# Prefix convolution taps read from PSUM, the gated product on GpSimd, fewer weight casts through scratch

## The edit

In prefix tiles ScalarE no longer copies xa to SBUF: it copies the last three columns into a halo and writes the fourth tap with the bias as before. VectorE's three other taps read PSUM, for two channel blocks in turn; the bank comes free after the last of them. GpSimd makes the tile's first three columns whole from the halo (three small operations for the tile and one for each block). The product of input gate and convolution goes from VectorE to GpSimd in the prefix, with a sigmoid on ScalarE in place of tanh and one half.

Blocks 5 to 9 (gr, sa, sb) are no longer cast into scratch: in the first own tile GpSimd loads them by casting DMA straight into the slots, and SyncE writes the slots back to scratch for the later tiles. The remaining eight copies are all cast in the prefix, 1, 2, 3 and 2 in its tiles (before 0, 2, 3 and 3, and five later). In the last prefix tile GpSimd waits for tile 4's input ahead of the casts, not for tile 5's. Four of the first five blocks are written back after the load of tile 4's input, and tile 5's input is loaded behind the writing back of block 5.

```diff
-PREFIX_CASTS = (0, 2, 3, 3)
+SOFT_FIRST = (5, 6, 7, 8, 9)
+PREFIX_CASTS = (1, 2, 3, 2)
-    CAST_REST = [5, 6, 7, 8, 9, 10, 11, 12, 13, 23, 25, 27, 29]
+    CAST_REST = [10, 11, 12, 13, 23, 25, 27, 29]
...
         if nm == "xa":
-            return "a_xa" if st > NST else "a_tap", n + 1
+            return ("d_cv", conv_done(n)) if st < NST else ("a_tap" if st == NST else "a_xa", n + 1)
...
-            for s in range(3):
-                keep(s)
+            keep(FIRST[0], 0, 16)
             sync.dma_start(out=cb, in_=cb_d).then_inc(sems["l_cb"], 16)
             load_x(4)
             load_rotary(3)
-            keep(3)
-            keep(4)
+            load_rotary(4)
+            for s in range(1, 5):
+                keep(FIRST[s], s, 16)
...
+            keep_upto(w_keeps[0][3])
             load_x(5)
...
+            def tap(st, j, i):
+                k, xc = 2 - i, xc4[j]
+                if i:
+                    q.wait_ge("d_cv", tap_no[st, j, i - 1] + 1)
+                else:
+                    q.wait_ge("a_tap", 4 * st + j + 1)
+                v.scalar_tensor_tensor(out=xc[:, 3 - k:T], in0=psum(("xa", st, j))[:, 0:T - 3 + k],
+                                       scalar=convw[:, j, k:k + 1], in1=xc[:, 3 - k:T], op0=ALU.mult,
+                                       op1=ALU.add).then_inc(sems["d_cv"], 1)
...
             def prefix(st):
-                for j in range(4):
-                    conv(st, j)
+                for j in (0, 2):
+                    for i in range(3):
+                        tap(st, j, i)
+                        tap(st, j + 1, i)
...
-                    for j in range(4):
-                        gated(st, j)
                     rope("k", st, 3)
                     value_decayed(st, 3)
...
+            def gated(st, j):
+                L3 = lru3(st, j)
+                q.wait_ge("a_ti", 4 * st + j + 1)
+                p.tensor_tensor(out=L3, in0=L3, in1=xc4[j], op=ALU.mult).then_inc(sems["p_u"], 1)
...
             def prefix(st):
+                if st > 0:
+                    edges(st)
                 for j in range(4):
+                    if st > 0:
+                        gated_in(st - 1, j)
                     conv_bf16(st, j)
-                if st > 0:
-                    for j in range(4):
-                        gated_in(st - 1, j)
+                for j in range(4):
+                    gated(st, j)
...
-                q.wait_ge(*x_in(st + 2, 0))
-                q.wait_ge(*x_in(st + 2, 7))
+                ahead = min(st + 2, NST)
+                q.wait_ge(*x_in(ahead, 0))
+                q.wait_ge(*x_in(ahead, 7))
```

More of the change, by code:

```diff
@@ L277, in build_nc @@
     xa_ext = [sb(f"xa_ext{j}", [128, T + 3]) for j in range(4)]
+    halo = sb("halo", [128, 2, 4, 5])
+    edge_p = sb("edge_p", [128, 4, 3, 3])
+    edge = sb("edge", [128, 4, 3])
     rl = [sb(f"rl{i}", [128, T]) for i in range(2)]
@@ L350, in build_nc @@
     wibd = sb("wibd", [128, 512], BF16)
-    small = sb("small", [128, 24])
+    small = sb("small", [128, 25])
     nsp, n4sp, n8sp = small[:, 0:4], small[:, 4:8], small[:, 8:12]
@@ L354, in build_nc @@
     sixt, epsc, onec, lnq = small[:, 20:21], small[:, 21:22], small[:, 22:23], small[:, 23:24]
+    fourth = small[:, 24:25]
     PB = [nc.alloc_psum_tensor(f"psP{i}", [128, 512], F32).ap() for i in range(2)]
@@ L538, in build_nc @@
     w_end = {}
+    w_first = {}
+    w_keeps = []
     for pos, (kind, st, i) in enumerate(walk):
@@ L543, in build_nc @@
                 w_order.append(key)
+                w_first[key] = pos
             w_end[key] = (pos, finished(kind, st, i))
@@ L554, in build_nc, with shifted_halo, gated_done @@
             s = min(range(5), key=lambda s: w_end[in_slot[s]][0])
-            name = ("l_s%d" if key[1] in SOFT else "l_w%d") % s
+            once = key[0] == NST and key[1] in SOFT_FIRST
+            soft = key[1] in SOFT or once
+            name = ("l_s%d" if soft else "l_w%d") % s
             w_uses[name] += 1
-            (w_soft if key[1] in SOFT else w_loads).append((key[1], s, in_slot[s], w_end[in_slot[s]]))
+            before = in_slot[s] if in_slot[s][0] == NST and in_slot[s][1] in FIRST + SOFT_FIRST else None
+            (w_soft if soft else w_loads).append((key[1], s, before, w_end[in_slot[s]]))
             w_place[key] = (s, name, 16 * w_uses[name])
+            if once:
+                w_keeps.append((key[1], s, 16 * w_uses[name], w_first[key]))
             in_slot[s] = key
     walk_pos = {step: pos for pos, step in enumerate(walk)}
-    CAST_REST = [5, 6, 7, 8, 9, 10, 11, 12, 13, 23, 25, 27, 29]
-    def conv_done(n):
-        return 3 * (n + 1) if n < 4 * NST + 4 else 12 * NST + 12 + 4 * (n - 4 * NST - 3)
+    CAST_REST = [10, 11, 12, 13, 23, 25, 27, 29]
+    tap_no = {}
+    for st in range(NALL):
+        if st < NST:
+            for j in (0, 2):
+                for t in range(3):
+                    for jj in (j, j + 1):
+                        tap_no[st, jj, t] = len(tap_no)
+        else:
+            for j in range(4):
+                for t in range(3 if st == NST else 4):
+                    tap_no[st, j, t] = len(tap_no)
+    def conv_done(n):
+        return tap_no[n // 4, n % 4, 2 if n < 4 * NST + 4 else 3] + 1
+    def shifted_halo(par):
+        h = halo[:, par]
+        return bass.AP(h.tensor, h.offset, [h.ap[0], (5, 4), (1, 3), (1, 3)])
+    def gated_done(n):
+        return ("p_u", n + 1) if n < 4 * NST else ("d_u", n + 1 - 4 * NST)
     def h1(st):
@@ L631, in _, with keep @@
             load_x(3)
-            def keep(s):
-                q.wait_ge(f"l_s{s}", 16)
-                if s == 0:
+            def keep(b, s, val):
+                q.wait_ge(f"l_s{s}", val)
+                if b == FIRST[0]:
                     q.wait_ge("l_half", 16)
-                sync.dma_start(out=scr[FIRST[s]], in_=wring[:, s, :]).then_inc(sems[f"l_c{FIRST[s]}"], 16)
-            for s in range(3):
-                keep(s)
+                sync.dma_start(out=scr[b], in_=wring[:, s, :]).then_inc(sems[f"l_c{b}"], 16)
+            keep(FIRST[0], 0, 16)
             sync.dma_start(out=cb, in_=cb_d).then_inc(sems["l_cb"], 16)
@@ L643, in _, with keep_upto @@
             load_rotary(3)
-            keep(3)
-            keep(4)
+            load_rotary(4)
+            for s in range(1, 5):
+                keep(FIRST[s], s, 16)
+            keeps = list(w_keeps)
+            def keep_upto(pos):
+                while keeps and keeps[0][3] <= pos:
+                    b, s, val, _pos = keeps.pop(0)
+                    keep(b, s, val)
+            keep_upto(w_keeps[0][3])
             load_x(5)
-            load_rotary(4)
+            load_rotary(5)
             for i, (b, s, before, (_pos, freed)) in enumerate(w_loads):
-                if i == 2:
-                    load_rotary(5)
+                keep_upto(_pos)
                 q.wait_ge(freed[0], freed[1])
-                if before[0] == NST and before[1] in FIRST:
+                if before:
                     q.wait_ge(f"l_c{before[1]}", 16)
@@ L914, in tables @@
                     a.preload_act_table_set(names[0])
+            SIGM = "sigmoid_and_others"
             EXP, SQRT, LN, GELU = ("exp_and_others", "sqrt_and_others", "natural_log_exp_and_others",
@@ L976, in norm @@
                 if i == 0:
-                    q.wait_ge("d_one", 5)
+                    q.wait_ge("d_one", 6)
                 tables(LN)
@@ L987, in xa @@
                 q.wait_ge("pe_xa", n + 1)
-                if st > 0:
+                if st > NST:
                     q.wait_ge("d_cv", conv_done(n - 4))
-                    q.wait_ge("p_h", n - 3)
+                    q.wait_ge("p_h", n - 3 - 4 * NST)
                 if st == NST + 1:
                     q.wait_ge("a_sb", 8)
-                a.copy(out=xa_ext[j][:, 3:T + 3], in_=psum(("xa", st, j))).then_inc(sems["a_xa"], 1)
+                if st >= NST:
+                    a.copy(out=xa_ext[j][:, 3:T + 3], in_=psum(("xa", st, j))).then_inc(sems["a_xa"], 1)
+                else:
+                    if st >= 2:
+                        q.wait_ge("p_eg", 3 * (st - 1))
+                    last3 = xa_ext[j][:, 0:3] if st == NST - 1 else halo[:, st % 2, j, 0:3]
+                    a.copy(out=last3, in_=psum(("xa", st, j))[:, T - 3:T]).then_inc(sems["a_xa"], 1)
                 if st <= NST:
                     if st > 0:
-                        q.wait_ge("d_u", n - 3)
+                        q.wait_ge(*gated_done(n - 4))
                         q.wait_ge("p_xcb", n - 3)
@@ L1011, in gates @@
                 n, m = 4 * st + j, st - NST
-                tables(EXP, GELU)
+                if st < NST:
+                    tables(SIGM)
+                else:
+                    tables(EXP, GELU)
                 q.wait_ge("pe_gtr", n + 1)
@@ L1037, in gates @@
                     q.wait_ge("pe_o", 4 * m)
-                a.activation(out=lru3(st, j), in_=GY, func=AF.Tanh, bias=hbi[:, j:j + 1],
```

(56 more changed lines are left out.)

5 lines of the change are left out of this document (3 added, 2 removed).

## The program it belongs to

```python
# x: (4, 4096, 1024) f32; LRU_WIDTH 512; 8 retention heads of 64; CONV_WIDTH 4; D_FF 4096
h = rmsnorm(x, norm1_g)
xa, ga, q, k, v, gr, sa, sb = jnp.split(h @ w_in, offsets, axis=-1)
xa = causal_depthwise_conv(xa, conv_w, conv_b)            # 4 taps along the sequence
r = sigmoid(xa @ w_r + b_r); i = sigmoid(xa @ w_i + b_i)  # blocks of 64 channels
log_a = -RG_C * r * softplus(-lam); a = exp(log_a)
u = sqrt(-expm1(2 * log_a)) * (i * xa)
hs = scan(hs = a * hs + u)                                # along the sequence
ya = gelu(ga) * hs
ret = chunkwise_retention(rotary(q), rotary(k), v)        # a state is carried over the sequence
yb = silu(gr) * headnorm(ret)
m = sigmoid(sa) * (ya @ w_branch_a) + sigmoid(sb) * (yb @ w_branch_b)
x = x + m @ w_out
x = x + square(relu(rmsnorm(x, norm2_g) @ w_ff1)) @ w_ff2
return rmsnorm(x, norm_f_g)
```

## The kernel as it stood

| what | before |
| --- | --- |
| time, median of 3 runs (range) | 1082.3 us (1082.1 to 1083.32) |
| profiled execution: its time, span of its slowest core | 1082.27 us, 1080.5 us |
| TensorE busy / VectorE / ScalarE / GpSimd | 93% / 48% / 46% / 44% |
| VectorE busy from 110 to 120 us | 10.00 of 10 us |
| granted TensorE clock from 190 to 200 us | 0.66 |
| share of the DMA engines' time from 160 to 170, from 190 to 200 us | 1.00, 0.03 |
| median from issue to landing to 400 us: scratch from f32 / slot from f32 / slot from scratch / scratch from slot | 17.9 / 17.1 / 14.2 / 30.8 us |

### Its profile

How to read it: one execution, slowest core, us unless ns; L and a number is a source line. 1 busy time by engine, 2 the same in 40 slices (tenths; PEclk the granted TensorE clock), 3 DMA queues, 4 the chain that set the end, 5 groups by cost and what they waited for, 6 DMA issues and landing times.

```text
span 1080.5 us, 16458 instructions; the slowest of 8 cores (1073.6 to 1080.5 us)
## 1 busy us (share of the span) xinstructions
PE 1009.7 (93%) x5185; PEld 469.0 (43%) x5185; DVE 518.8 (48%) x770; ACT 497.2 (46%) x797; POOL 470.7 (44%) x482
## 2 busy tenths in 40 slices
PE   4898897779999999999999999999999999999996
PEld 1343333334444445444444454444444544444455
DVE  2879997664656414235565143256461442430024
ACT  3888883485445524234455433334653323143211
POOL 1243235336438944206278633052696340446400
PEclk9999999899999999999999999999999999999998
DMA  8899989454969994576377736674668465598632
GB/s 177 244 232 185 195 153 127 94 200 117 187 132 158 168 210 114 170 264 207 84 152 156 166 109 186 225 212 128 129 142 181 106 184 181 145 160 172 151 89 78
DMA packets 25923, 174.77 MB, mean 162 GB/s; under 512 B 2896, under 2 KB 5072, under 8 KB 6992
## 3 DMA queue, kind: packets, MB, share of 16 engines
q0 software_dynamic: 8976, 73.93, 41.8%
q1 hardware_dynamic: 16000, 93.50, 26.0%
q10 hardware_dynamic: 864, 6.29, 1.4%
HBM read 229.28 MB, written 27.26 MB: 237 GB/s over the span
## 4 chain that ended last, share of the span: by engine, by line
PE 73%; DVE 7%; issue 6%; DMA 5%; ACT 5%; POOL 4%; DVEq 0%; ACTq 0%; POOLq 0%; SPq 0%
PE psF L864 19%; PE psF L851 16%; PE psP L710 11%; PE psP L732 8%; PE psF L833 5%; DMA sb_wring<-scr 3%; PE psF L710 3%; PE psX L825 3%; PE psY L825 2%; DVE sb_R L1455 2%; DMA sb_wring<-wblk 2%; ACT L914 1%; PE psP L843 1%; PE psS L700 1%; PE psF L843 1%
## 5 line engine op out<-in xcount | busy, mean ns | idle before, releaser
L851 PE MATMUL psF<-sb_h,sb_wring 128*128 128x512 bf16 x1024 | 231.9, 379 | 2.9 <-ACT sb_rl L1179 2.6
L864 PE MATMUL psF<-sb_hid,sb_wring 128*128 128x512 bf16 x928 | 209.6, 379 | 0.0
L1914 POOL TENSOR_TENSOR sb_hid<-sb_rl 128x512 bf16<-128x512 f32 x128 | 137.6, 1078 | 127.7 <-ACT sb_rl L1179 124.9
L710 PE MATMUL psP<-sb_h,sb_wring 128*128 128x512 bf16 x608 | 151.4, 388 | 13.3 <-DVE sb_h L1405 9.1
L851 PEld LDWEIGHTS psF<-sb_h,sb_wring 128*128 128x128 bf16 x1024 | 99.7, 98 | 125.5 <-issue 6.5
L732 PE MATMUL psP<-sb_wring,sb_h 128*128 128x512 bf16 x592 | 141.5, 382 | 11.6 <-DMA sb_wring<-scr 7.4
L1179 ACT ACTIVATE sb_rl<-psF 128x512 f32<-128x512 f32 x128 | 75.9, 596 | 141.3 <-PE psF L851 112.4
L864 PEld LDWEIGHTS psF<-sb_hid,sb_wring 128*128 128x128 bf16 x928 | 88.3, 98 | 98.6
L710 PEld LDWEIGHTS psP<-sb_h,sb_wring 128*128 128x128 bf16 x608 | 59.8, 99 | 94.2 <-issue 30.4
L732 PEld LDWEIGHTS psP<-sb_wring,sb_h 128*128 128x128 bf16 x592 | 57.3, 98 | 82.0 <-issue 17.0
L1405 DVE SCALAR_TENSOR_TENSOR sb_h<-sb_x,sb_ca,sb_rstd 128x512 bf16<-128x512 f32 x88 | 62.9, 768 | 24.8 <-ACT sb_rstd L983 24.8
(11 more groups left out here) (211 smaller groups left out, 1439.0 us busy)
## 6 DMA issues: line engine op xcount, KB each, us to landing
sb_wring<-scr SPq DMA_DIRECT2D x67, 1024.0 KB, 6.8
sb_wring<-wblk POOLq DMA_DIRECT2D x52, 1024.0 KB, 10.6
scr<-wblk POOLq DMA_DIRECT2D x13, 1024.0 KB, 17.9
sb_x<-xt SPq DMA_DIRECT2D x10, 1024.0 KB, 17.3
outT<-sb_x ACTq DMA_DIRECT2D x6, 1024.0 KB, 6.8
scr<-sb_wring SPq DMA_DIRECT2D x5, 1024.0 KB, 30.8
sb_x<-xt POOLq DMA_DIRECT2D x2, 1280.0 KB, 7.7
sb_x<-xt SPq DMA_DIRECT2D x4, 512.0 KB, 7.8
```

Source lines behind the costliest of these rows:

```text
L710: ins = pe.matmul(out, lhsT=w3[:, c, cols], rhs=h1(st)[:, c, :], start=(c == 0), stop=(c == 7))
L851: ins = pe.matmul(out, lhsT=w3[:, c, (u % 4) * 128:(u % 4 + 1) * 128], rhs=H[1][:, c, :], start=(c == 0), stop=(c == 7))
L864: ins = pe.matmul(out, lhsT=w3[:, f, :], rhs=hid[:, f, :], start=(f == 0), stop=(f == 31))
L1914: p.tensor_tensor(out=hid[:, u, :], in0=rl[u % 2], in1=rl[u % 2], op=ALU.mult).then_inc(sems["p_hid"], 1)
```

## Timing with the edit

The kernel now needs 0.79% less time.

The kernel takes 1073.38 us in the median of six runs, against 1081.72 us before: a ratio of 0.9921 (95% interval 0.9908 to 0.9934), so 8.3 us were won of the 15 us that were forecast. Two of the six runs, 1087.86 and 1246.79 us, were slow ones with a lower granted clock on some cores, and the ratio goes by the other four. The profiled execution took 1071.83 us, its slowest core 1070.3 us.

A forecast was written before the change was run, and what follows sets the result against it. The prediction took VectorE to bound the prefix and the late gr block to hold TensorE in the first own tile: 1082.3 - 9 - 6 = 1067 us, 8 times in 10 between 1055 and 1080 us.

The forecast's parts named there:

- 9 us from the prefix: Prefix: PSUM taps and moved gated products free 3.9 us a tile; 1.7 us returns as waiting, leaving 2.2 us, 9 over four.
- 6 us from the transfers: First own tile: the gr block lands before TensorE needs it; 6 us counted of a visible wait of 5.1 plus 2.1 us.
- the removal of the later casts: Behind the gr block's wait: the removed casts lie under a busy TensorE, so they give nothing.
- in the prefix VectorE sets the pace: Prefix, 140 to 150 us: VectorE, busy 10.00 of 10 us, is the limit, with TensorE at 9.20.
- GpSimd has room: Prefix: GpSimd, busy 1.26 of 10 us, can take about 5.0 us of gated products a tile.
- the 0.69 us of the rotary product: Prefix: a tap reading PSUM was priced like the rotary product that reads PSUM, 688 ns; three taps 2.06 us, before 2.37.
- The rival: Casting loads of gr, sa, sb each come some 5 us later, TensorE waits at four, 1088 us; slower had chance 0.11.

## Afterwards

### Why the prediction was right in its direction and wrong in its parts

The direction was right, and the time lies in the stated range, but by luck in part: one half of the sum was too large, the other too small, and the two errors offset each other. The sum was 9 us from the prefix and 6 us from the transfers. Measured, the prefix half alone gave 1.3 us (1078.94 against 1080.28 us), the transfers alone 11.0 us (1069.28 against 1080.28 us), and both together 8.3 us (1073.38 against 1081.72 us). Added to the transfers, then, the prefix half cost some 3 to 5 us.

**The main cause: the gr block no longer lies behind the casts.** The sixth weight block, that of gr, came in the kernel before by a plain transfer of SyncE issued at 161.0 us, 3.7 us behind the first of three casting DMAs of GpSimd. It took 31.1 us, and TensorE stood 7.4 us. What these two queues moved meanwhile, in the kernel before from 160 to 170 us (packets, MB, share of 16 engines):

```profile
q0 software_dynamic: 43, 1.05, 91.6%
q1 hardware_dynamic: 26, 0.21, 8.5%
```

The casting queue (q0) holds the DMA engines for 91.6% of their time, the plain one (q1) for 8.5%, with 0.21 MB in 10 us. With one cast moved from the last prefix tile to the first, two casts came 3.3 us behind the block, and the same plain transfer of 1 MB landed in 6.5 us. In the changed kernel the block goes through the casting queue itself, behind two casts issued 17 us earlier, and lands in 20.9 us. The position of tile 5's input has no effect beyond the noise (1073.80 us with it early, 1073.38 us with it late). What was not tried is the direct load without any move of the casts, or the move without the removal of the five later casts, so the shares of these are open. The Trainium skill ("DMA: Bandwidth & Descriptors", Queues, rings and completion order) states that a DMA engine takes turns between queues packet by packet. The rows don't show such turns: from 161 to 168 us, right behind the block's issue, they hold 16 packets of the casting queue and none of the plain one. Why the plain queue got so little stays open.

**A second cause, which the prediction left out: GpSimd's own wait.** In the kernel before GpSimd stood 15.9 us for tile 5's input, so that four of its products ran beside a tap of VectorE at the start of the first own tile. The tap took 6.12 us in place of 0.75 us, and TensorE waited 2.1 us behind it, on all eight cores. With the transfers alone changed the tap took 1.7 us and that wait was gone. With only GpSimd's wait moved to tile 4's input the tap took 1.75 us. With one cast moved and GpSimd still waiting for tile 5's input, it took 5.10 us, TensorE waited 3.6 us, and of the block's whole gain only about 2.6 us were left in the time (1079.06 against 1081.71 us).

**The size of the transfers' gain was too small.** The 6 us stood for the wait at the gr block alone, 7.2 us less 1 us. Left out were the 2.1 us just named, and TensorE's clock: from 190 to 200 us, after the wait, it was 0.66 in the mean on the slowest core, between the levels of 1.2 and 2.4 GHz, and the gr block's first eight products took 3.57 us and the next eight 2.17 us, each in place of 1.89 us.

```profile
190.00:200.00 10.00, 7.69 (x51) 3.66 (x52) 3.15 (x6) 3.27 (x5) 0.70 (x1) 0.66 0.03 12
```

With the transfers alone changed the clock there was 1.00 on that kernel's slowest core. An estimate from these rows: 6.8 us at the block (median of the cores), 2.1 us behind the tap and some 2 us of clock make the 11.0 us. The prediction put the removal of the later casts at nothing; with these casts and without them the kernels took 803 us behind the first own tile's branches.

**The step that failed: "in the prefix VectorE sets the pace".** It was read from a stretch in which VectorE was busy 10.00 of 10 us. That stretch holds the scans and the normalized input, and these do lie on the path; the taps do not. The loop runs from the normalized input over TensorE's products xa, k and v to the value product, at which VectorE waited 1.24 us for TensorE already in the kernel before, then over the scans and the next normalized input. The taps lie beside TensorE's products. The gated products did reach the path at one place: they stood ahead of a rotary product for which TensorE waited 1.6 us in a tile. That wait went with them, but nothing was won: TensorE now started the tile after a wait of 1.5 us and ran its next products at a lower clock, eight of them in 3.51 us in place of 1.89 us, so that from a tile's first chunk to the third of its four xa blocks it took 9.3 us, where it had taken 9.2 us. Removing about 3 us of work per tile from VectorE (four products of 0.69 us, little from the taps) left the loop at 33.4 us, where it was 32.9 us.

**"GpSimd has room" was true and beside the point.** Its product, 1.27 us alone, made the scans that ran beside it 2.22 us long, where they take 1.25 us without it. That delays the next tile's input by 1.3 us, TensorE stands up to 1.7 us at the start of a tile, and its clock at the end of the prefix is 0.66 on all eight cores, where it was 0.83 to 0.85. With the product back on VectorE, and all else kept, the kernel took 1066.15 us, some 7 us better (1073.38 us with it on GpSimd; 1073.80 us, on the chip of this run, with tile 5's input early as well), although VectorE had more to do. That is 3.1 us better than the transfers alone, and the three prefix tiles were 3.0 us shorter, so the rest of the prefix half is worth that much. The Trainium skill ("SBUF — State Buffer", Who interferes with whom) states that a VectorE instruction with two inputs in SBUF contends with a GpSimd instruction that reads SBUF. The trace agrees for the scans (1.25 and 2.22 us) and for the tap with both inputs in SBUF (0.75 and 6.12 us), and the taps with one input from PSUM stayed at 0.74 to 0.75 us beside GpSimd's work.

**The smaller terms.** A tap from PSUM took 0.74 us and not the 0.69 us of the rotary product. The rival, that loads of gr, sa and sb come late and TensorE waits at four of them, did not happen: behind the gr block it waited for no weight block of the first own tile on any core.

### What to carry to other kernels

An engine that is full in a stretch need not set the pace there: follow the loop once around, and take as gain only what is removed between its waits. Before a product moves to an idle GpSimd, look at what VectorE runs at that moment: a scan on the path beside it can cost more than the product saved. The same holds for a wait on GpSimd: the products behind it move with it, and may land beside a tap. In this kernel a plain transfer that the next stage needed was slow when issued behind casting DMAs; it was faster ahead of them, or behind them on their own queue.

### What was not expected of the hardware

- Behind three casting DMAs a plain transfer of 1 MB took 31.1 us, ahead of two of them 6.5 us; a plain one of 256 KB, with other plain transfers and six casting DMAs about it, took 63.6 us.
- A scan of 128x512 f32 took 1.25 us alone and 2.22 us beside a GpSimd product of 1.27 us, which itself took 1.41 us there.
- A single tap with both inputs in SBUF, 0.75 us alone, took 6.12 us when four GpSimd products ran beside it, though it had started 0.6 us ahead of them.
- After a wait of 1.6 us at the start of the first own tile TensorE's clock from 150 to 160 us was 0.66; with the gated product on VectorE, and no such wait over 0.4 us, it was 1.00 on the slowest core. That the wait is what lowers the clock was not tried by itself.
